# First two tiles of layer 0 taken chunk by chunk, and key rows interleaved, in an eight-core diffusion backbone

### Which function is being tuned?

```python
mod = jax.nn.silu(c) @ ada_w[l] + ada_b[l]                 # c: (1, 1024), ada_w[l]: (1024, 3072)
shift, scale, gate = jnp.split(mod[:, None, :], 3, axis=-1)
...                                                        # the same for the context rows, with c_ctx
h = rmsnorm(x, norm_pre[l]) * (1.0 + scale) + shift
y = mixer(h, ...)                                          # projections h @ w_in, mixer, @ w_out
x = x + gate * rmsnorm(y, norm_post[l])
...
s = jnp.einsum('bhmqd,bhmkd->bhmqk', q, k) * (DIFF_DH ** -0.5)     # layer 1: 8 heads, 2 maps of width 64
p = jax.nn.softmax(s, axis=-1)
a = p[:, :, 0] - lam * p[:, :, 1]
o = jnp.einsum('bhqk,bhkv->bhqv', a, v)
```

### What does the change do?

The conditioning weights are laid out on the host as eight column slabs of 1 MB, one for each chunk of 128 channels, with 128x128 blocks as the stationary operand and the two conditioning columns moving; each slab alone gives the shift and scale of its chunk. Slab c and weight chunk c are queued in turn. Tiles 0 and 1 are transposed first, and both are scaled, split and multiplied chunk by chunk. Tile 2's rows are loaded during this. The slots for slabs go from 7 to 6. In layer 1 the high and low parts of the keys are rows of one tensor, loaded by one transfer over 128 partitions; the queries' parts are each stored twice, so that they too are loaded over 128 partitions.

```diff
-ADA_SLOTS = 7
+ADA_SLOTS = 6
+RAMP = 2
...
-    kT1 = [dram(f"kT1_{part}", (AH, P, T)) for part in ("hi", "lo")]
-    qT1 = [dram(f"qT1_{part}", (AH, P, OWN)) for part in ("hi", "lo")]
+    kT1 = dram("kT1", (AH, P, 2, T))
+    qT1 = [dram(f"qT1_{part}", (AH, P, 2, OWN)) for part in ("hi", "lo")]
...
         def sp_setup(e):
...
+            for c in range(KC):
+                if c >= ADA_SLOTS:
+                    e.wait_ge(s_ada_used, c - ADA_SLOTS + 1)
+                e.dma_start(ada[:, c % ADA_SLOTS], A["ada_w0"][c]).then_inc(s_ada[c % ADA_SLOTS], 16)
+                if c == 0:
+                    sp_load(e, 0, 1, 0, 1, True)
+                if c == KC - 1:
+                    e.wait_ge(*weights_done(0, 0))
+                e.dma_start(w_first[c], weight_chunk(0, c)).then_inc(s_w_first[c], 16)
...
+                if c == 5:
+                    sp_load(e, 0, 2, 1, 0, False)
...
         def act_setup(e):
...
+            for c in range(KC):
+                e.wait_ge(s_w_first[c], 16)
+                e.activation(whi[0][:, c, :], w_first[c], ACT.Copy).then_inc(s_w_hi, 1)
+                for t in range(RAMP):
+                    e.wait_ge(s_r_raw, RAMP * c + t + 1)
+                    e.activation(a_hi[t][:, c, :], ramp_raw[:, t, c, :], ACT.Copy).then_inc(s_r_hi, 1)
...
+        def pe_ramp_mod(e, c):
+            e.wait_ge(s_ada[c % ADA_SLOTS], 16 * (c // ADA_SLOTS + 1))
+            ge(e, s_r_sc, 2 * c)
+            for h in range(2):
+                for k in range(KC):
+                    mm = e.matmul(mod_ps[:, c, h, :], ada[:, c % ADA_SLOTS, k, h, :], cond_silu[:, k, :],
+                                  start=(k == 0), stop=(k == KC - 1))
+            mm.then_inc(s_ada_used, 1)
...
+        def pe_ramp_mm(e, t, c):
+            e.wait_ge(s_r_lo, RAMP * c + t + 1)
+            e.wait_ge(*weights_done(0, c))
+            for a, w in ((a_hi[t], whi[0]), (a_hi[t], wlo[0]), (a_lo[t], whi[0])):
+                for b in range(2):
+                    mm = e.matmul(y_ps[t][:, b, :], a[:, c, :], w[:, c, b * HB:(b + 1) * HB],
...
         def pe_setup(e):
...
+            pe_ramp_xT(e, 0, range(KC))
+            pe_ramp_mod(e, 0)
+            pe_ramp_xT(e, 1, range(4))
+            for c in range(1, KC):
+                pe_ramp_mod(e, c)
+                if c == 5:
+                    e.wait_ge(s_r_raw, RAMP * 4)
+                    pe_ramp_xT(e, 1, range(4, KC))
+                if c < KC - 1:
+                    for t in range(RAMP):
+                        pe_ramp_mm(e, t, c - 1)
+            for t in range(RAMP):
+                for c in (KC - 2, KC - 1):
+                    pe_ramp_mm(e, t, c)
+                if t == 0:
+                    pe_xT(e, 0, RAMP)
...
         def dve_setup(e):
...
+            for c in range(KC):
+                e.wait_ge(s_ada_used, c + 1)
+                e.tensor_scalar(shift[:, 0, c, :], mod_ps[:, c, 0, :], adab[:, 0, c:c + 1], None, ALU.add)\
+                    .then_inc(s_r_sc, 1)
...
+                for t in range(RAMP):
...
+                    e.tensor_scalar(ramp_raw[:, t, c, :], ramp_xT(t, c), scale[:, 0, c, 0:1], shift[:, 0, c, 0:1],
+                                    ALU.mult, ALU.add).then_inc(s_r_raw, 1)
...
+                if c % 2 == 0:
+                    first_lo(e, c)
+                for t in range(RAMP):
+                    e.wait_ge(s_r_hi, RAMP * c + t + 1)
+                    e.tensor_tensor(a_lo[t][:, c, :], ramp_raw[:, t, c, :], a_hi[t][:, c, :], ALU.subtract)\
+                        .then_inc(s_r_lo, 1)
...
         def sp_store(e, p, L, j):
...
+                for dst, part in zip(qT1, (yT_hi, yT_lo)):
+                    for x in range(2):
+                        rows = dst[:, :, x].rearrange("h d (t p) -> t d h p", p=P)[L]
+                        e.dma_start(rows, part.bitcast(F32)[:, :, :]).then_inc(s_yst, 16)
...
         def sp_att_q(e, u):
...
-            for d in range(2):
-                for x, part in enumerate(qT1_s):
-                    e.dma_start(q_st[slot].bitcast(F32)[d * DH:(d + 1) * DH, x], part[h, t]).then_inc(s_q_in[slot], 16)
+            for x, part in enumerate(qT1_s):
+                e.dma_start(q_st[slot].bitcast(F32)[:, x], part[h, t]).then_inc(s_q_in[slot], 16)
 
         def sp_att_k(e, h):
 
             for c in range(KPH):
                 cols = slice(c * KS, (c + 1) * KS)
-                for x, part in enumerate(kT1_s):
-                    e.dma_start(k_st[parity(h)].bitcast(F32)[x * DH:(x + 1) * DH, :, cols], part[h, :, :, cols])\
-                        .then_inc(s_k_in[parity(h)] if h else s_k0_in[c], 16)
+                e.dma_start(k_st[parity(h)].bitcast(F32)[:, :, cols], kT1_s[h, :, :, cols])\
+                    .then_inc(s_k_in[parity(h)] if h else s_k0_in[c], 16)
```

More of the change, by code:

```diff
@@ L202, in build @@
         minus_one = sb("minus_one", [P, 2])
+        adab_one = sb("adab_one", [P, KC])
         dec_cols = sb("dec_cols_s", [P, 2])
@@ L220, in build @@
         setup_bufs = ExitStack()
-        ada = sb("ada", [P, ADA_SLOTS, 2 * D], at=setup_bufs)
+        ada = sb("ada", [P, ADA_SLOTS, KC, 2, P], at=setup_bufs)
         lam_in = sb("lam_in", [P, 4, DH], at=setup_bufs)
         lam_prod = sb("lam_prod", [P, DH], at=setup_bufs)
+        ramp_raw = sb("ramp_raw", [P, RAMP, KC, P], at=setup_bufs)
+        ramp_end = nc.sbuf_bytes_remaining
         setup_bufs.close()
@@ L230, in build @@
         mid_start = nc.sbuf_bytes_remaining
+        assert ramp_end >= mid_start, "the first tiles' rows run past weight set 1"
         x_in = sb("x_in_s", [P, 2, D], at=mid)
@@ L356, in build @@
         s_ada_used = sem("s_ada_used")
-        s_mod_rows = sem("s_mod_rows")
-        s_mod_cols = sem("s_mod_cols")
+        s_r_mod = sem("s_r_mod")
+        s_r_sc = sem("s_r_sc")
+        s_r_raw = sem("s_r_raw")
+        s_r_hi = sem("s_r_hi")
+        s_r_lo = sem("s_r_lo")
+        s_r_xT = sem("s_r_xT")
         s_c_in = sem("s_c_in")
@@ L486, in base, with yT_stored @@
             return tiles_before(p, want)
+        def yT_stored(n):
+            return 32 * min(n, NT) + 64 * max(n - NT, 0)
         def stage_left(e):
@@ L509, in build, with ramp_xT @@
                    w_raw[:, 0, :]]
-        mod_rows = a_raw.rearrange("p j k n -> p (j k n)")[0:2, :]
-        mod_ps = ps[0:2, 0:4, :].rearrange("p b n -> p (b n)")
-        mod_cols = ps[:, 0, 0:4 * KC].rearrange("p (b s) -> p b s", s=2)
+        mod_ps = ps[:, 7, 0:4 * KC].rearrange("p (c h s) -> p c h s", h=2, s=2)
+        def ramp_xT(t, c):
+            if t == 0:
+                return ps[:, 4 + c // 4, (c % 4) * P:(c % 4 + 1) * P]
+            return ps[:, 6, (c % 4) * P:(c % 4 + 1) * P]
         def sp_setup(e):
             e.dma_start(cond[:, :, :], A["cond"]).then_inc(s_const, 16)
+            sp_load(e, 0, 0, 0, 0, True)
             e.dma_start(ident[:, :], A["ident"]).then_inc(s_const, 16)
@@ L519, in sp_setup @@
             e.dma_start(adab[:, :, :], A["adab_cols"]).then_inc(s_const, 16)
[L520 to L526, removed]
+            for c in range(KC):
[7 more added lines that the diff above has]
+                e.dma_start(w_first[c], weight_chunk(0, c)).then_inc(s_w_first[c], 16)
+                if c == 1:
                     e.dma_start(own_rows[:, :], A["own_rows"]).then_inc(s_more, 16)
@@ L532, in sp_setup @@
                     e.dma_start(npost[:, :, :], A["npost_cols"]).then_inc(s_more, 16)
[L533 to L537, removed]
+                if c == 5:
+                    sp_load(e, 0, 2, 1, 0, False)
+        LAM_AFTER = 2
         def act_setup(e):
[L541 to L545, removed]
             e.wait_ge(s_const, 16 * N_FIRST)
@@ L550, in act_setup @@
             act_norm(e, 0, 0, 0)
[L551 to L558, removed]
@@ L559, in act_setup @@
             act_square(e, 0, 0, 1)
-            split_first(range(1))
-            act_hi(e, 0, 0, 0, 0)
             act_norm(e, 0, 1, 1)
-            split_first(range(1, KC))
-            act_square(e, 0, 1, 0)
+            for c in range(KC):
[4 more added lines that the diff above has]
+                    e.activation(a_hi[t][:, c, :], ramp_raw[:, t, c, :], ACT.Copy).then_inc(s_r_hi, 1)
+                if c == LAM_AFTER:
+                    e.wait_ge(s_set, 10)
+                    e.activation(lam_exp[:, :], lam_sum[:, :], ACT.Exp).then_inc(s_sete, 1)
+                    e.activation(log_g[:, :, :], log_e[:, :, :], ACT.Exp).then_inc(s_sete, 1)
+                    e.wait_ge(s_set, 15)
+                    e.activation(c_dec[:, :, :], log_g[:, :, :], ACT.Exp, scale=float(P))
+                    e.activation(k_dec[:, :, :], k_arg[:, :, :], ACT.Exp).then_inc(s_sete, 1)
+                if c == 5:
+                    act_square(e, 0, 1, 0)
+                if c == KC - 1:
+                    act_norm(e, 0, 2, 0)
@@ new lines, in pe_ramp_mod, with pe_ramp_xT @@
+        def pe_ramp_mod(e, c):
[6 more added lines that the diff above has]
```

(120 more changed lines are left out.)

### What does the profiler show before the change?

One profiled execution on the slowest core, in us unless ns is written; L12 is line 12 of the kernel. 1 busy time (PEld: TensorE's weight loads), 2 busy tenths in 40 slices (PEclk: granted clock), 3 DMA queues, 4 the chain that ended last, 5 costly groups with the idle time before them and its releaser, 6 DMA issues.

```text
span 1801.7 us, 22186 instructions; the slowest of 8 cores (1767.0 to 1801.7 us)
## 1 busy us (share of the span) xinstructions
PE 1701.6 (94%) x8681; PEld 1422.5 (79%) x8681; DVE 869.1 (48%) x1300; ACT 550.7 (31%) x843; POOL 535.9 (30%) x471
## 2 busy tenths in 40 slices
PE   6899999999999997988999999899999999788897
PEld 1688888888788887988888888788888888577785
DVE  0655554665323325778422235556522225468872
ACT  1422322111242112223222233333311112367772
POOL 0433331111021113233244443233311111156653
PEclk9999999999999998989999999999999999899999
DMA  8566657778577659879444535666653335787841
GB/s 276 160 160 167 172 164 212 219 213 220 135 194 179 175 159 251 228 216 273 152 164 170 174 135 174 175 185 185 183 164 117 118 115 165 183 193 182 208 123 49
DMA packets 171544, 319.34 MB, mean 177 GB/s; under 512 B 13872, under 2 KB 91824, under 8 KB 170416
## 3 DMA queue, kind: packets, MB, share of 16 engines
q1 hardware_dynamic: 170864, 315.83, 62.8%
q0 software_dynamic: 576, 2.10, 0.4%
HBM read 214.59 MB, written 103.28 MB: 176 GB/s over the span
## 4 chain that ended last, share of the span: by engine, by line
PE 72%; DMA 13%; DVE 6%; SPq 3%; issue 2%; ACT 2%; POOL 1%; DVEq 0%; ACTq 0%; POOLq 0%
PE ps L1394 60%; DMA x_in_s<-x 4%; DMA k_st<-kT_lo 4%; DMA vg_in<-vg 3%; PE ps L574 1%; SPq L1859 1%; PE ps L1369 1%; PE ps L2020 1%; PE ps L2021 1%; PE ps L1992 1%; PE ps L1759 1%; PE ps L2033 1%; PE ps L813 1%; ACT yT_hi L1178 1%; PE ps L1771 1%
## 5 line engine op out<-in xcount | busy, mean ns | idle before, releaser
L1394 PE MATMUL ps<-whi,a_hi 128*128 128x512 f32 x1824 | 571.5, 395 | 8.6 <-DVE a_lo L1250 6.3
L1394 PE MATMUL ps<-wlo,a_hi 128*128 128x512 f32 x1824 | 563.0, 390 | 0.0
L1394 PE MATMUL ps<-whi,a_lo 128*128 128x512 f32 x1824 | 562.7, 390 | 0.0
L1394 PEld LDWEIGHTS ps<-wlo,a_hi 128*128 128x128 f32 x1824 | 343.0, 188 | 72.3
L1394 PEld LDWEIGHTS ps<-whi,a_lo 128*128 128x128 f32 x1824 | 342.9, 188 | 72.0
L1394 PEld LDWEIGHTS ps<-whi,a_hi 128*128 128x128 f32 x1824 | 337.0, 188 | 77.2 <-DVE a_lo L1250 5.8
L1150 ACT ACTIVATE a_hi<-a_raw 128x1024 fp32r<-128x1024 f32 x114 | 120.4, 1056 | 395.3 <-DVE a_raw L1243 211.1
L1039 POOL TENSOR_TENSOR wlo<-w_raw,whi 128x1024 fp32r<-128x1024 f32 x48 | 118.1, 2461 | 333.4 <-ACT whi L1046 333.4
L1250 DVE TENSOR_TENSOR a_lo<-a_raw,a_hi 128x1024 fp32r<-128x1024 f32 x114 | 169.4, 1486 | 89.4 <-ACT a_hi L1150 89.2
L1279 DVE COPY y_out<-ps 128x512 f32<-128x512 f32 (+1 forms) x54 | 46.9, 869 | 297.9 <-ACT y_out L1163 160.7
L1066 POOL TENSOR_TENSOR y_out<-t_cos,t_sin 128x1024 f32<-128x1024 f32 x38 | 95.0, 2499 | 206.9 <-DVE t_sin L1271 206.9
(11 more groups left out here) (183 smaller groups left out, 1844.2 us busy)
## 6 DMA issues: line engine op xcount, KB each, us to landing
a_raw<-hT SPq DMA_DIRECT2D x54, 512.0 KB, 6.4
x_in_s<-in_x_all SPq DMA_DIRECT2D x36, 512.0 KB, 6.1
hT<-a_raw SPq DMA_DIRECT2D x36, 512.0 KB, 3.9
w_raw<-in_od_w_in SPq DMA_DIRECT2D x32, 512.0 KB, 6.2
w_raw<-in_ev_w_in SPq DMA_DIRECT2D x20, 512.0 KB, 7.0
qk<-y_out SPq DMA_DIRECT2D x18, 512.0 KB, 5.8
vg<-y_out SPq DMA_DIRECT2D x18, 512.0 KB, 4.1
pg<-y_out SPq DMA_DIRECT2D x18, 512.0 KB, 4.8
```

The source lines that it names most:

```text
L1394: mm = e.matmul(y_ps[j][:, b, :], a[:, k, :], w[:, k, b * HB:(b + 1) * HB], start=(k == 0 and a is a_hi[j] and w is hi), stop=(k == KC - 1 ...
```

### How fast was the old version?

| | us |
|---|---|
| median of 3 runs (lowest, highest) | 1791.11 (1789.67, 1804.43) |
| the profiled execution's own time | 1803.52 |
| its span on the slowest core (core 7) | 1801.7 |
| spans of all cores | 1767.0 to 1801.7 |
| TensorE busy | 1701.6 (94%) |
| VectorE, ScalarE, GpSimd busy | 869.1, 550.7, 535.9 |
| granted TensorE clock, mean of core 7 | 0.979 |

### What did the forecast say?

The prediction took DMA to bind the changed opening, TensorE almost as tight, and key waits, then softmax work, to bind attention. It summed 1791 - 15 (opening) - 8 (attention) + 2 (query store) = 1770 us, range 1754 to 1788.

### Faster or slower?

Slower: a run takes 0.62% more time than it did.

The changed kernel takes 1810.28 us (median of 21 runs, lowest 1799.17), the kernel before 1804.43 us beside it (median of 21, lowest 1785.92). The ratio is 1.0062, 95% interval 1.0041 to 1.0084: slower by 0.6%, where 1.2% faster was forecast.

What follows compares the result with a forecast made beforehand.

Steps and rivals of the forecast that it cites:

- 15 us from the opening: Opening: projections of tiles 0 and 1 start as slabs land, so tile 2 starts 15 us earlier than about 80 us.
- 8 us from attention: Attention: one key transfer over 128 partitions and half the issues save about half of 16.0 us of key waits.
- 2 us for storing the queries twice: Query store before attention, already 10.69 us on the chain: storing queries twice was charged 2 us.
- TensorE's work was put at 49 us: Opening: loads 24 us, two tiles 22 us, transposes 3 us, from 11 us on; almost as tight as DMA.
- The limit by transfers: Opening: DMA binds, 13.5 MB at 276 GB/s, last chunk near 49 us, another 14 us before tile 2 at 63 to 65.
- The case named as the way to no gain: Two loads per conditioning matmul, 48 us for 128; tile 2 near 84 us, query store eats attention gain: about 1793 us.

### Why was the prediction wrong?

The forecast was 1770 us for 1791, a gain of 21 us: 15 us from the opening, 8 us from attention, less 2 us for storing the queries twice. Measured is a ratio of 1.0062; on 1791 us, the median of the first three runs that the sum began with, that is 1802 us, above the range of 1754 to 1788. A time within 1% had been given a chance of 0.39, but not for what happened.

The main cause: the conditioning product in its new shape, with two moving columns, holds TensorE through the whole opening, and the granted clock falls beside it, so the projections that were to fill the time of the transfers run mostly at the 1.2 GHz level. Tile 2, the first that is not taken chunk by chunk, starts at 95.3 us on the mean of the cores in place of 81.1 us, where 63 to 65 us was forecast. With 128 columns in place of 2 in each conditioning matmul, all else kept, it starts at 75.0 us and the kernel takes 0.9954 of the time before (interval 0.9921 to 0.9987), where the changed kernel takes 1.0062.

- **The opening was forecast 15 us shorter, with the transfers as the limit, because TensorE's work was put at 49 us: this step failed, in two terms.** First, 128 weight loads of 188 ns were counted as 24 us for the conditioning product. The trace has 256 loads, two for each of these matmuls of 32-bit operands, and the eight slabs (each an eighth of the conditioning weights) take 36.9 us. The 188 ns was the load of the split operands in the long passes. Second, two projection tiles were counted at the full rate, 22 us. They take 36.9 us, because most of their matmuls follow each other at 0.43 us in place of 0.23 us. With 4.5 us of transposes TensorE's work comes to 78 us in place of 49 us. It begins at 12.3 us, and with 5.4 us of waits for split rows that gives the 96.0 us at which tile 2 starts on core 1.
- **The clock was left out.** No term of the forecast is for it: a tile was priced from rows at the full rate. In the changed kernel the granted clock is 0.65 from 52 to 80 us. TensorE does not idle there (26.16 us of 28 are busy); what it did before the clock fell was matmuls of two columns. The Trainium skill, "TensorE: Matmul & The Clock Gate", section "What's actually happening", says that the clock is set by how busy TensorE has been. In this case the profile shows TensorE almost fully busy and the clock fell all the same; with the same loads and 128 columns it stayed at 1.00 from 18 to 44 us.
- **The limit by transfers was nearly right, and not reached.** The last chunk was put near 49 us and tile 2 some 14 us behind it. The transfers of the changed kernel end at about 52 us. Most of the difference is a unit: the 13.5 MB were counted in 1024 x 1024 bytes and are 14.2 MB in the unit of the rate, 51 us at the same 276 GB/s. With seven eighths of the conditioning left out, tile 2 starts at 65.7 us and the ratio is 0.9861 (0.9802 to 0.9920): the rest of the schedule does what was forecast of it.
- **Attention was forecast 8 us shorter, half of the 16.0 us of waits for keys; it is 15.4 us shorter.** The mechanism was right, the size was not. First to last scores go from 193.6 to 178.2 us. All waits for keys go (7.8 to 16.0 us over the cores before), and the softmax waits of 10.8 us stay as they were, so the softmax did not take up half of the gain. Without the waits TensorE's clock is also higher: on core 7 it goes from 0.92 to 0.95, and the same work takes 167.22 us of TensorE in place of 173.36 us. Neither was in the forecast of one half. With only the layout of keys and queries changed and the old opening kept, the kernel takes 0.9938 of the time (0.9892 to 0.9985). A transfer to 128 partitions lands in 9.7 us (median, 1152 KB) where each of two to 64 partitions took 12.9 us (576 KB). The Trainium skill, "DMA: Bandwidth & Descriptors", section "Rules for kernel authors", says that two transfers to disjoint partition halves serialize and one over 128 partitions is to be used. The trace agrees that the one is quicker; that the halves go one after the other it does not show, for the two of a pair, issued one right behind the other, landed after 11.5 and 13.5 us (medians).
- **The doubled query store was charged 2 us, and costs 2.3 us** from the first query tile to the first scores (2.4 us with the old opening kept).
- **The case named as the way to no gain was half right.** It had two loads for each conditioning matmul, 48 us for all, and tile 2 near 84 us, with the attention gain eaten by the query store: 1793 us. The two loads are there, at 36.9 us for all. It missed that the clock takes the projections along, and it set the attention gain at nothing. So it came near the time by two errors that cancel.

By the starts of matmuls, mean of the eight cores, the opening costs 16.4 us by the second of the nine passes, the query store 2.3 us, and attention gives back 15.4 us: 3.3 us. A longer key pass (the projection of the keys) adds 4.3 us, and 1.8 us go elsewhere: 5.8 us, by which the spans differ on the mean. The longer key pass stays open. It was there on one die (240 to 244 us, with 10 to 13 us of waits of TensorE for normalised rows) and not on the other (228 to 229 us, with waits under 2 us). With the old opening kept it was on no core; but the kernel before has 235.5 and 237.0 us on two of its cores, and with seven eighths of the conditioning left out 243.8 and 244.4 us stand on two others. So it comes and goes between cores and executions, and no run isolates it.

### What carries over to other kernels?

Cost a new matmul shape by records of that shape, loads and operand type included, and ask what it does to the clock of its neighbours: here projections that were woven between two-column matmuls ran at half rate (0.43 us in place of 0.23 us a matmul) on an engine that the profile shows as busy. Where a shape moves few columns, give it more columns or turn the operands round so that the long side moves (as in the kernel before, whose conditioning product ran at a granted clock of 1.00 from 18 to 44 us), before weaving it between projections; and check that the weaving pays at all, for with 128 columns the new opening was no faster than the old one beside the same layout of keys (0.9954 and 0.9938). Fill all 128 partitions with one transfer where two halves would do the same, even at the price of a second store.

### What did the runs show of the hardware?

- More columns made TensorE faster: with 128 moving columns the same 256 loads and matmuls of the conditioning took 29 us, with 2 columns 36.9 us, and the 96 projections between them 25 us in place of 36.9 us.
- The granted clock of the records isn't the whole story at the start: it reads 1.00 until 35 us in the changed kernel, while projection matmuls at 28 to 32 us already follow each other at 0.43 us, the pace that other rows have at a granted clock of 0.50 (55 to 60 us).
- The two-column matmuls were, after the start, not the ones that paid for the lower clock: from the third on, a slab of them took 3.6 to 4.3 us, against 3.5 to 3.6 us with 128 columns, while most of the projections behind it ran at 0.43 us in place of 0.23 us a matmul.
